# A two-layer decoder step on one core: layers written out, and the norm between layers joined to the block behind it

## The diff under test

The loop over layers becomes a Python loop, so both layers are written out and each has its own semaphores; `clear_all` goes. The norm that leads into a layer's input projection (ln_in for layer 0, ln2 of layer 0 for layer 1) is now made inside the projection's block: its mean is made at the end of the block before, its sums of squares go to four column groups of 32 and are joined by a product with ones, and scale, bias, high part and low part go column tile by column tile, followed by TensorE's steps for output tiles 0 and 1. The high part is made by ScalarE straight from the scaled value with the bias; `xT` itself gets its bias later, among the products. In the down projection the last three steps go output tile by output tile, and add and sum are interleaved. Layer 1's ln2 shares a block with the output, whose stores are made by half rows. The norm ln1 stays as it is.

```diff
...
+        lncol = small[:, 0:16].rearrange("p (k r) -> p k r", k=KD)
+        norm_sq = arena[:, 0:KD * T].rearrange("p (j t) -> p j t", j=KD)
+        norm_rstd, norm_lv, norm_parts = (Ff[:, i * T:(i + 1) * T] for i in range(3))
+        B_MEAN, B_PART = 0, 2
+        def mean_product(x, start, stop):
+            for h in range(2):
+                last = pe.matmul(ps[:, B_MEAN + h, 0:HALF], C("mean"), x[:, h * HALF:(h + 1) * HALF],
+                                 start=start, stop=stop)
+            return last
+        def sums_of_squares(e, s_sq, s_part, s_pkept, s_var):
+            for k in range(KD):
+                e.wait_ge(s_sq, k + 1)
+                g = k % 4
+                for h in range(2):
+                    last = pe.matmul(ps[32 * g:32 * g + 32, B_PART + h, 0:HALF], C("mean")[:, 0:32],
+                                     norm_sq[:, k, h * HALF:(h + 1) * HALF], start=(k < 4), stop=(k >= 4),
+                                     skip_group_check=True)
+                if k >= 4:
+                    last.then_inc(s_part, 1)
+            e.wait_ge(s_pkept, 1)
+            for h in range(2):
+                last = pe.matmul(ps[:, B_MEAN + h, 0:HALF], C("ones"), norm_parts[:, h * HALF:(h + 1) * HALF],
+                                 start=True, stop=True)
+            last.then_inc(s_var, 1)
+        def centered(s_ctr):
+            for k in range(KD):
+                dve.tensor_tensor(two(xT[:, k]), two(xT[:, k]), halves(B_MEAN), ALU.subtract).then_inc(s_ctr, 1)
+        def squares(e, s_ctr, s_sq, s_part, s_pkept):
+            for k in range(KD):
+                e.wait_ge(s_ctr, k + 1)
+                act.activation(norm_sq[:, k], xT[:, k], ACT.Square).then_inc(s_sq, 1)
+            e.wait_ge(s_part, 4)
+            act.activation(two(norm_parts), halves(B_PART), ACT.Copy).then_inc(s_pkept, 1)
+        def reciprocal_deviation(e, s_var, s_rstd):
+            e.wait_ge(s_var, 1)
+            act.activation(two(norm_lv), halves(B_MEAN), ACT.Ln, bias=C("eps_ln"), scale=1.0 / 32)
+            e.drain()
+            act.activation(norm_rstd, norm_lv, ACT.Exp, scale=-0.5).then_inc(s_rstd, 1)
         xtok = arena[:, 0:TT * D].rearrange("p (j t) -> p j t", j=TT)
         lnin = xcr[0:2, 0:D]
-        lncol = small[:, 0:16].rearrange("p (k r) -> p k r", k=KD)
         s_const, s_x, s_pg = sem("const_in"), sem("x_in"), sem("pages_in")
         s_tr, s_ev, s_idx = sem("x_transposed"), sem("x_kept"), sem("idx_ready")
+        s_sum0, s_mean0 = sem("x_summed"), sem("x_mean")
...
+                e.wait_ge(s_sum0, TT)
+                mean_product(xsum, True, True).then_inc(s_mean0, 1)
...
+                for j in range(TT):
+                    n = P if j < PT else NS
+                    e.wait_ge(s_ev, 2 * j + 2)
+                    dve.tensor_reduce(xsum[:, j * P:j * P + n],
+                                      xT[:, :, j * P:j * P + n].rearrange("p k t -> p t k"), AX.X, ALU.add
+                                      ).then_inc(s_sum0, 1)
...
-        layer_norm("ln0", lambda k: lncol[:, k, 0:1], lambda k: lncol[:, k, 1:2])
...
-        clear_all()
-        with nc.Fori(0, DEPTH) as L:
+        for L in range(DEPTH):
+            ring_full, prod, down_step, stored, conv_stored, s_ffr = layer_semaphores(L)
+            stores = [0]
+            new_stage()
...
+                    def step(i, k):
+                        if i == 0:
+                            e.wait_ge(s_xh, k + 1)
+                        for n, (w, x) in enumerate(((wh, xh_in), (wl_in, xh_in), (wh, xl_in))):
+                            if i == 0 and n == 2:
+                                e.wait_ge(s_xl, k + 1)
+                            for h in range(2):
+                                last = pe.matmul(ps[:, 2 * i + h, 0:HALF], w[:, i, k, :],
+                                                 x[:, k, h * HALF:(h + 1) * HALF], start=(k == 0 and n == 0),
+                                                 stop=(k == KD - 1 and n == 2))
+                        if k == KD - 1:
+                            last.then_inc(prod, 1)
...
-                    for i in range(N_PROJ):
+                    sums_of_squares(e, s_sq, s_part, s_pkept, s_var)
+                    for h in range(4):
+                        pe.matmul(ps[:, 6, 0:256], C("ones"), C("sel")[:, 0:256], start=True, stop=True)
+                    e.wait_ge(s_wl, 1)
+                    e.wait_ge(s_rstd, 1)
+                    for k in range(KD):
+                        step(0, k)
+                        if k == 3:
+                            e.wait_ge(s_wl, 2)
+                        if k >= 4:
+                            step(1, k - 4)
+                    for k in range(KD - 4, KD):
+                        step(1, k)
+                    for i in range(2, N_PROJ):
                         e.wait_ge(s_wl, i + 1)
                         if i >= 3:
                             e.wait_ge(s_kept, i - 2)
-                        split_product(e, i, 2 * (i % 3), wl_in, xh_in, xl_in, s_xl if i == 0 else None)
+                        split_product(e, i, 2 * (i % 3), wl_in, xh_in, xl_in)
...
-                    high_x(xh_in, xT, s_xh)
+                    squares(e, s_ctr, s_sq, s_part, s_pkept)
                     high(0)
-                    high(1)
+                    reciprocal_deviation(e, s_var, s_rstd)
+                    for k in range(KD):
+                        e.wait_ge(s_nrm, k + 1)
+                        act.activation(xh_in[:, k], xT[:, k], ACT.Identity, bias=lncol[:, k, 1:2]).then_inc(s_xh, 1)
+                        if k == 1:
+                            high(1)
...
+                        if i < KD:
+                            e.wait_ge(s_xl, i + 1)
+                            act.activation(xT[:, i], xT[:, i], ACT.Identity, bias=lncol[:, i, 1:2]).then_inc(s_bia, 1)
...
-                    low_x(e, xl_in, xT, xh_in, s_xh, s_xl)
+                    def scaled(k):
+                        dve.scalar_tensor_tensor(out=xT[:, k], in0=xT[:, k], scalar=lncol[:, k, 0:1], in1=norm_rstd,
+                                                 op0=ALU.mult, op1=ALU.mult).then_inc(s_nrm, 1)
+                    centered(s_ctr)
+                    e.wait_ge(s_ctr, KD)
+                    e.wait_ge(s_rstd, 1)
+                    scaled(0)
+                    scaled(1)
+                    for k in range(KD):
+                        if k + 2 < KD:
+                            scaled(k + 2)
+                        e.wait_ge(s_xh, k + 1)
+                        dve.scalar_tensor_tensor(out=xl_in[:, k], in0=xT[:, k], scalar=lncol[:, k, 1:2],
+                                                 in1=xh_in[:, k].bitcast(F32), op0=ALU.add, op1=ALU.subtract
+                                                 ).then_inc(s_xl, 1)
...
+                    act.activation(lncol, par[:, :, G2:G2 + 2], ACT.Copy).then_inc(s_lnc, 1)
                     for s, group, k in down_steps:
...
-                    for s, group, k in down_steps:
+                    def step(s, m, k):
+                        for w, x in ((whd, hh), (whd, hl), (wld, hh)):
+                            for h in range(2):
+                                last = pe.matmul(ps[:, 2 * m + h, 0:HALF], w[:, s % 4, m * P:(m + 1) * P],
+                                                 x[:, s % 4, h * HALF:(h + 1) * HALF],
+                                                 start=(k == 0 and w is whd and x is hh),
+                                                 stop=(k == KF - 1 and w is wld))
+                        return last
+                    for s, group, k in down_steps[:-3]:
                         e.wait_ge(s_wl, s + 1)
                         e.wait_ge(s_hl, s + 1)
                         for m in range(4):
                             if group and k == 0:
                                 e.wait_ge(s_dk, m + 1)
-                            for w, x in ((whd, hh), (whd, hl), (wld, hh)):
-                                for h in range(2):
-                                    last = pe.matmul(ps[:, 2 * m + h, 0:HALF], w[:, s % 4, m * P:(m + 1) * P],
-                                                     x[:, s % 4, h * HALF:(h + 1) * HALF],
-                                                     start=(k == 0 and w is whd and x is hh),
-                                                     stop=(k == KF - 1 and w is wld))
+                            last = step(s, m, k)
                             if k == KF - 1:
                                 last.then_inc(s_dg if m < 3 else down_step, 1)
                         if k < KF - 1:
                             last.then_inc(down_step, 1)
+                    for m in range(4):
+                        for s, group, k in down_steps[-3:]:
+                            if m == 0:
+                                e.wait_ge(s_wl, s + 1)
+                                e.wait_ge(s_hl, s + 1)
+                            last = step(s, m, k)
```

(71 more changed lines are left out.)

44 lines of the change are left out of this document (17 added, 27 removed).

## What the kernel has to compute

```python
x = layernorm(x, ln_in_g, ln_in_b)
for i in range(2):
    h = x @ w_in[i]                       # 2680 columns: SSD | GLA | MLA
    m = concat(SSD(h), GLA(h), MLA(h)) @ w_out[i]
    x = layernorm(ALPHA * x + m, ln1_g[i], ln1_b[i])
    a, b = split(x @ ffn_w_up[i], 2)
    f = (gelu(causal_conv(a)) * b) @ ffn_w_down[i]
    ple = sigmoid(x @ ple_w_gate[i]) * (p[i] @ ple_w_proj[i])
    x = layernorm(ALPHA * x + f + ple, ln2_g[i], ln2_b[i])
# layernorm(x) = (x - mean) * rsqrt(mean((x - mean)^2) + 1e-5) * g + b, over the 1024 features
```

## The kernel as it stood

| | us |
|---|---|
| three runs | 2360.1, 2362.49, 2367.8 |
| median | 2362.49 |
| profiled execution, device time | 2367.72 |
| its span | 2365.9 |
| mean granted clock of TensorE | 0.888 of full speed |

### Its profile

One profiled execution on the slowest core, in us unless ns is written; L12 is line 12 of the kernel. 1 busy time (PEld: TensorE's weight loads), 2 busy tenths in 40 slices (PEclk: granted clock), 3 DMA queues, 4 the chain that ended last, 5 costly groups with the idle time before them and its releaser, 6 DMA issues. The chain is left out here.

```text
span 2365.9 us, 39388 instructions
## 1 busy us (share of the span) xinstructions
PE 2060.7 (87%) x16323; PEld 1874.0 (79%) x16323; DVE 944.5 (40%) x1477; ACT 774.1 (33%) x1395; POOL 654.4 (28%) x332
## 2 busy tenths in 40 slices
PE   4998896789879999989959988947979899999996
PEld 3997663668869999989859965636868799999995
DVE  3332534744332333345416045365442143333553
ACT  4333323143241222233344232323332422222433
POOL 0441100610222444334224311034113234333440
PEclk8998875589789999999979977756989999999998
DMA  2431003054112222222033210020812032323210
GB/s 93 133 63 38 7 5 102 1 206 166 40 46 90 72 92 86 81 84 97 10 105 90 28 44 1 23 84 18 296 63 72 28 108 72 107 71 107 67 63 38
DMA packets 168755, 177.25 MB, mean 75 GB/s; under 512 B 47198, under 2 KB 151302, under 8 KB 166340
## 3 DMA queue, kind: packets, MB, share of 16 engines
q1 hardware_dynamic: 163884, 132.58, 18.3%
q0 software_dynamic: 4608, 41.95, 4.8%
q10 hardware_dynamic: 100, 0.46, 0.1%
HBM read 166.11 MB, written 8.86 MB: 74 GB/s over the span
## 5 line engine op out<-in xcount | busy, mean ns | idle before, releaser
L337 POOL TENSOR_TENSOR w_low<-ring,w_high 128x1024 fp32r<-128x1024 f32 x120 | 290.9, 2425 | 615.7 <-ACT w_high L333 615.7
L356 PE MATMUL ps<-x_high,w_high 128*128 128x272 f32 x1664 | 347.3, 291 | 28.3 <-DVE x_low L347 22.3
L333 ACT ACTIVATE w_high<-ring 128x1024 fp32r<-128x1024 f32 x166 | 174.8, 1055 | 541.8 <-PE ps L356 487.8
L356 PE MATMUL ps<-x_low,w_high 128*128 128x272 f32 x1664 | 344.2, 288 | 0.0
L356 PE MATMUL ps<-x_high,w_low 128*128 128x272 f32 x1664 | 343.3, 288 | 0.0
L356 PEld LDWEIGHTS ps<-x_high,w_high 128*128 128x128 f32 x1664 | 261.8, 189 | 30.0 <-DVE x_low L347 23.2
L356 PEld LDWEIGHTS ps<-x_low,w_high 128*128 128x128 f32 x1664 | 263.3, 190 | 0.0
L356 PEld LDWEIGHTS ps<-x_high,w_low 128*128 128x128 f32 x1664 | 262.5, 189 | 0.0
L356 PE MATMUL ps<-x_high_in,w_high 128*128 128x272 f32 x736 | 154.3, 291 | 44.9 <-POOL w_low_in L337 44.9
L2538 DVE TENSOR_SCALAR arena<-arena,parb 128x560 f32<-128x560 f32 x44 | 84.4, 1918 | 273.0 <-ACT arena L2486 273.0
L337 POOL TENSOR_TENSOR w_low_in<-ring,w_high 128x1024 fp32r<-128x1024 f32 x46 | 109.8, 2389 | 270.8 <-ACT w_high L333 270.8
(11 more groups left out here) (400 smaller groups left out, 3527.9 us busy)
## 6 DMA issues: line engine op xcount, KB each, us to landing
ring<-in_ffn_w_up SPq DMA_DIRECT2D x44, 1024.0 KB, 5.8
ring<-in_ffn_w_down SPq DMA_DIRECT2D x20, 1024.0 KB, 5.1
ring<-in_w_in SPq DMA_DIRECT2D x18, 1024.0 KB, 5.4
ring<-in_w_out SPq DMA_DIRECT2D x8, 1024.0 KB, 7.1
ring<-in_ple_w_gate SPq DMA_DIRECT2D x8, 1024.0 KB, 5.1
big<-in_state_ssm SPq DMA_DIRECT2D x16, 256.0 KB, 4.4
out_ssm_sample<-big SPq DMA_DIRECT2D x4, 1024.0 KB
arena<-in_x_prompt SPq DMA_DIRECT2D x1, 2048.0 KB
```

What stands on the lines that cost most here:

```text
L333: act.activation(wh[:, i % 2], ring[:, n % RING, :, c0:c0 + P], ACT.Copy).then_inc(s_high, 1)
L337: pool.tensor_tensor(low[:, i % 2], ring[:, n % RING, :, c0:c0 + P], wh[:, i % 2].bitcast(F32), ALU.subtract).then_inc(s_low, 1)
L356: last = pe.matmul(ps[:, b + h, 0:HALF], w[:, i % 2, k, :], x[:, k, h * HALF:(h + 1) * HALF], start=(k == 0 and x is x_high and w is wh), ...
```

## Timing with the edit

Run time went down by 1.6%.

| | before | changed |
|---|---|---|
| median of four runs, us | 2362.19 (2360.1 to 2367.8) | 2324.26 (2318.17 to 2331.95) |
| ratio, 95% interval | | 0.984 (0.980 to 0.987) |
| profiled execution, span | 2367.7, 2365.9 | 2318.2, 2316.4 |
| mean granted clock | 0.888 | 0.896 |

The change saves 37.9 us by the medians, where 48.6 was forecast, and 49.5 by the two profiled executions. A later series gave 2321.9 against 2363.0, ratio 0.9838 (0.9813 to 0.9863): 41 us. Why the pair of profiles shows more than the medians is the first experiment's question.

What follows compares the result with a forecast made beforehand. TensorE, busy for 87% of the span, was taken to bound the kernel, with idle time in three serial chains between stages. Savings 17.5+23.4+10.3-2.6 = 48.6 us from the 2362.5 median gave 2314 us, range 2299 to 2334.

Steps and rivals of the forecast that it cites:

- Up to S: Stretch before the first mean subtraction: 5.9 us shorter at the start, 4.0 at both later places.
- S: Moment VectorE starts to subtract the mean; forecast 27.2 us at the start, E+2.6 at the later places.
- the middle: Layer 1's input projection, E to the second product's end: 34.0 us against 57.4, saving 23.4.
- E: End of a layer's last down product; 1171.58 and 2326.09 us in the kernel before.
- the start: Layer 0's input projection, up to the second product's end: 58.6 us against 76.08, saving 17.5.
- S to T: Centering, squares, their sums, Ln and Exp: 13.3 us against 11.9 at the start before, no gain by itself.
- T: Moment VectorE starts to scale by the deviation; forecast S+13.3, or S+12.5 at the last norm.
- the rival of the column tiles: In the sums of squares, column tiles don't overlap: 4.4 us more at three places, 2327 us; chance 0.12.
- T to the second product: Input projection's column-paced scales and low parts, one GpSimd collision, remaining TensorE steps: 18.1 us, ending at S+31.4.
- the rival of the clock: TensorE stays at 1.2 GHz through the paced projection steps: 9 us later twice, 2332 us; chance 0.08.
- The output: Last norm and half-width stores, E to the span's end: 29.5 us against 39.8, saving 10.3.
- The costs: Adds and sums interleaved at the down half, 1.1 us a layer, and a column copy, 0.2 a layer: 2.6 together.

Runs made afterwards that it cites:

- the first experiment: The changed kernel measured and traced again, nothing edited: median 2321.9 us, ratio 0.9838 to the kernel before.
- e6: Changed kernel with the five starting reductions reading adjacent elements of the constants instead of strided rows: one run 2323.6 us.
- e7: Changed kernel with the first block's memsets ahead of the reductions and page-index products ahead of the mean: median 2322.6 us.
- e5: Changed kernel with sums of squares at full width, without the copy and the product with ones: median 2323.4 us.
- e1: The changed kernel again, nothing edited: median 2321.9 us, ratio 0.9838 to the kernel before.
- e3: Changed kernel with the four adds before the sums at the down projection's first half: median 2315.2 us.
- e9: Changed kernel with ScalarE's first high weight half made after the Exp instead of ahead of the Ln: median 2321.7 us.
- e8: Changed kernel with ScalarE's second high weight half made right after the first, ahead of the Ln: median 2320.3 us.
- e10: Changed kernel with the edits of e3, e7 and e8 together: median 2312.4 us, ratio 0.9780 to the kernel before.
- e11: As e10, with three additions in place of each strided reduction at the start: median 2313.4 us.

## Looking back

### Why the prediction was right, and where it was off

- *Up to S.* In the middle S = E+2.5 (2.6 said). At the start 29.8 against 27.2, the largest miss: the five reductions, priced 1.22 by a row that reads adjacent elements, started 1.85 apart because of the stride (1.8 us in all, e6); mean and index chain took 0.3 each more than said. I had named both queued behind the reduction and left them there; e7 shows 2.5 us in that order.
- *S to T.* S+12.7 (13.3 said), and the Ln waits for its table, as said. The 11.9 of the kernel before, to which I held it, is that of the start; in the middle and at the end it was 14.5 and 14.1, so there this part gains 1.8 and 2.3, within terms that are counted from E to their end. The row of 35 ns was the right one: the narrow products kept up with ScalarE's squares at 1.2 GHz, where full width fell behind (e5). What I had not seen is that full width would do as well at a high clock, so the rival of the column tiles, priced 4.4 at each of three places, would have cost 2.1 at one.
- *T to the second product.* Sixteen operations and one stretch of 2.1 us (2.2 said): the last low part at T+13.3 (13.6 said). Behind it I put 4.5 us; it took 6.1 and 6.6, because TensorE was at 1.2 GHz while it waited for columns (0.50 and 0.52 granted) and was about two steps behind when the last came. This is the rival of the clock in part: its 9 us a place were 1.6 to 2.1. The Trainium skill, "SBUF — State Buffer", SBUF: two separate sides, has VectorE blocked for the whole of a GpSimd instruction that was first at the port pair they share. The trace agrees: GpSimd's low(1) ends at 48.35, and the low part begun at 46.05 ends 0.6 later, 2.89 us long (2.88 in the middle) against 0.77.
- *The output.* E+28.5 (29.5 said).
- *The costs.* Some 4.5 instead of 2.6: the interleaving made waits of 1.6 us a layer (1.1 said), since the first sum met GpSimd, a meeting that I priced elsewhere and not here. Where the clock fell behind them the stage took 2 us more, a cost that I did not have at all.
- *The loop.* 3.8 us of branch, as said; no fetch stall that shows.
- *The sum.* 14.1+22.1+11.3-4.5 = 43, said 48.6; the term that failed most is the start (14.1 for 17.5), then the costs (4.5 for 2.6) and the middle (22.1 for 23.4); the output gave 1.0 more than said.
- The point was missed by 10 us: 5.6 by these terms, the rest within the medians' scatter. 2324.3 lies in the range of 2299 to 2334, which the rivals had widened, and at the upper edge of the 2304 to 2324 that the terms alone gave. "It is the slowest of the three shown" should have warned that the stages between the chains scatter: outside the three chains the two traces took 2192.6 and 2190.7 us, though the down stages had become 3.9 longer.

### What to carry to other kernels

Price a serial stretch between two fixed points and test each edit on that chain: in the changed kernel the chains repeated to 0.2 us (in the kernel before to 1.5) where totals scatter by 14. Putting a norm into the block of its consumer paid, as far as these runs tell, mostly by the loads, weight preparation and barrier that go under it (some 20 us, by subtraction), less by the fine interleaving (5). Then look which VectorE operations with two SBUF inputs meet a long GpSimd operation, and move that one to where VectorE waits anyway. Look also at short waits put into a dense stretch of TensorE: in 5 of 16 stages two waits of together 1.6 us cost 2 us more by the clock.

### What the runs showed of the hardware

- A reduction of 1024 elements into 128 results took 1.22 us over adjacent elements and 1.85 to 1.95 over eight rows 2176 bytes apart.
- GpSimd's low weight half of 128x1024 (2.4 us alone) stretched a VectorE operation with two SBUF inputs from 0.77 to 2.87 to 2.89 us in each of 18 meetings, two each in the changed kernel, e1 and e3 to e7, and four in e9; in e8, e10 and e11, where it was done before, none was stretched.
- The same SSD stage took 183.6 to 195.1 us; a granted clock of 0.78 went with 187.3 and 0.75 with 193.4. What sets the one or the other stays open.
- Behind waits of TensorE of 0.38, 1.18 and 0.38 us in an otherwise busy down stage, the granted clock fell to 0.5 in 5 of 16 stages and stayed at 1.00 in the others.
- A loop's branch back cost 3.8 us at the start of the second pass (5.80 against 1.97 us of ScalarE's wait); written out, both passes show 1.97.
